# Pool-branch products of three token slots placed in the first attention slot of a decoder block

## The diff under test

The u and pooled groups of slots 2, 1 and 3, in this order, all go into the queue at tile 54 of the first attention slot. The tokens of each are loaded into the one buffer for `hT3`; `mixed` of slots 2 and 1 is written to a DRAM tensor `mxs` and read back ahead of the first output group of the slot before. F4 of slots 3 and 2 then holds only output groups; F4 of slot 1 still holds the u groups of slot 0. The folds go in 20 chunks of 1024 columns through one staging buffer each way, placed elsewhere, instead of 10 chunks of 2048 through two, and reach to tile 235. A u group may start while the VectorE chain of the group before is still running; only its last matmul waits for it.

```diff
         def fold_load(n):
-            src = w_uc[:, n * 2048:(n + 1) * 2048] if n < 2 else w_gc[(n - 2) * 128:(n - 1) * 128, :]
-            P.emit("sync", I("dma_start", out=fsv[n % 2], in_=src), writes=[t_fs[n % 2]], stream=f"fst{n % 2}")
+            m = n - 4
+            src = w_uc[:, n * 1024:(n + 1) * 1024] if n < 4 else w_gc[(m // 2) * 128:(m // 2 + 1) * 128, (m % 2) * 1024:(m % 2 + 1) * 1024]
+            P.emit("sync", I("dma_start", out=fsv, in_=src), writes=[t_fs], stream="fst0")
...
-            seq += [("wu", 0, s), ("wo", 0, s), ("wo", 1, s)] if s > 1 else [("wu", 0, s)] if s > 0 else []
+            seq += [("wo", 0, s), ("wo", 1, s)] if s > 1 else [("wu", 0, s)] if s > 0 else []
...
-        def grp_pm(g):
+        def grp_pm(g, after=None):
...
+                if after:
+                    after()
...
+            if s > 1:
+                m0 = o[(0, 0)]["mms"][0]
+
+                def first_o():
+                    P.emit("sync", I("dma_start", out=view(o_mixed, [2048], BF16), in_=mxs[(s - 1) * 128:s * 128, :]), reads=[t_mxs[s - 1]],
+                           writes=[T["mixed"]], stream="mxi")
+                    m0()
+                o[(0, 0)]["mms"][0] = first_o
+                return [o[(hf, b)] for hf in range(2) for b in range(4)]
...
-                    if fq[0].get("chain") and (dq or tile_no[0] < dq_t[0] + 2):
+                    if len(fq[0]["mms"]) == 1 and (dq or tile_no[0] < dq_t[0] + 2):
...
+                if dq and g.get("chain") and cur_g[1] == len(g["mms"]) - 1:
+                    return
...
-        for n in range(10):
-            at(2 + 12 * n, lambda n=n: fold_load(n))
-            for q in range(4):
-                at(22 + 12 * n + q, lambda n=n, q=q: fold_mul(n, q))
+        for n in range(20):
+            t0 = 1 + 8 * n if n < 4 else 33 + 13 * (n - 4)
+            at(t0, lambda n=n: fold_load(n))
+            for q in range(2):
+                at(t0 + 6 + q, lambda n=n, q=q: fold_mul(n, q))
...
-        def prep3():
-            load_small()
-            load_wu3()
-            load_hT(3)
-        at(136, prep3)
-        at(200, half_gb)
+        t_mxs = [Tok(f"mxs{i}") for i in range(3)]
+        at(3, load_small)
+        at(34, lambda: load_hT(2))
+        at(44, load_wu3)
+        at(120, half_gb)
+
+        def spill_mixed(s):
+            P.emit("sync", I("dma_start", out=mxs[s * 128:(s + 1) * 128, :], in_=view(o_mixed, [2048], BF16)), reads=[T["mixed"]],
+                   writes=[t_mxs[s]], stream="mxo")
 
         def phase3():
             fq.extend([grp_halo(g) for g in range(4)])
-            u = [grp_u(3, g, lambda: wu3, lambda: T["wu"]) for g in range(4)]
-            pm = [grp_pm(g) for g in range(4)]
-            fq.extend([u[0], u[1], pm[0], u[2], pm[1], u[3], pm[2], pm[3]])
-        at(146, phase3)
+            first = {}
+            for s, nxt in ((2, 1), (1, 3), (3, None)):
+
+                def more(nxt=nxt):
+                    if nxt:
+                        load_hT(nxt)
+                        first[nxt]["nb"] = tile_no[0] + 9
+                u = [grp_u(s, g, lambda: wu3, lambda: T["wu"], more if g == 3 else None) for g in range(4)]
+                first[s] = u[0]
+                pm = [grp_pm(g, (lambda s=s: spill_mixed(s)) if g == 3 and s < 3 else None) for g in range(4)]
+                fq.extend([u[0], u[1], pm[0], u[2], pm[1], u[3], pm[2], pm[3]])
+        at(54, phase3)
...
-                if s > 0:
+                if s == 1:
                     last_pm = f4.pop()
+                else:
+                    last_pm = None
```

More of the change, by code:

```diff
@@ L232, in build_nc @@
     hsp = dbf("hsp", [NG * 128, 1024])
+    mxs = dbf("mxs", [3 * 128, 2048])
     P = Prog()
@@ L241, in build_nc @@
                                      "pcab", "pco", "pcp", "pc1", "pc2", "fst0", "fst1", "fwr0", "fwr1", "lxr2", "lxr3", "lsm", "lwu", "lht", "rg0", "rg1", "rg2",
-                                     "lxr0", "lxr1", "lxr4", "lxr5", "lht0", "lwo0", "lwo1", "ldn0", "ldn1", "ldn2", "ldn3", "sx0", "sx1", "sx2", "sx3", "sx4", "sx5", "ldo0", "ldo1",
+                                     "lxr0", "lxr1", "lxr4", "lxr5", "lht0", "mxo", "mxi", "lwo0", "lwo1", "ldn0", "ldn1", "ldn2", "ldn3", "sx0", "sx1", "sx2", "sx3", "sx4", "sx5", "ldo0", "ldo1",
                                      "so0", "so1", "ld_g2", "ld_g1", "ld_sg"] + [f"lf{i}" for i in range(8)]
@@ L679, in build_nc @@
         mhalf = small[:, 88:92]
-        o_fs = [T0 + 16384, T0 + 24576]; o_fo = [T0 + 32768, T0 + 36864]
-        fsv = [view(o, [2048], F32) for o in o_fs]; fov = [view(o, [2048], BF16) for o in o_fo]
-        t_fs = [M.tok(o, 8192, "fs") for o in o_fs]; t_fo = [M.tok(o, 4096, "fo") for o in o_fo]
+        o_fs = T0; o_fo = T0 + 67584
+        fsv = view(o_fs, [1024], F32)
+        fov = view(o_fo, [1024], BF16)
+        t_fs = M.tok(o_fs, 4096, "fs"); t_fo = M.tok(o_fo, 2048, "fo")
         t_wub = Tok("wub"); t_wch = [Tok(f"wch{i}") for i in range(8)]
@@ L686, in fold_load @@
         def fold_load(n):
-            src = w_uc[:, n * 2048:(n + 1) * 2048] if n < 2 else w_gc[(n - 2) * 128:(n - 1) * 128, :]
-            P.emit("sync", I("dma_start", out=fsv[n % 2], in_=src), writes=[t_fs[n % 2]], stream=f"fst{n % 2}")
+            m = n - 4
+            src = w_uc[:, n * 1024:(n + 1) * 1024] if n < 4 else w_gc[(m // 2) * 128:(m // 2 + 1) * 128, (m % 2) * 1024:(m % 2 + 1) * 1024]
+            P.emit("sync", I("dma_start", out=fsv, in_=src), writes=[t_fs], stream="fst0")
         def fold_mul(n, q):
-            k = n % 2
@@ L692, in fold_mul @@
[L692 to L696, removed]
-            sl = slice(q * 512, (q + 1) * 512)
-            P.emit("dve", I("tensor_tensor", out=fov[k][:, sl].rearrange("p (k c) -> p k c", c=w_),
-                            in0=fsv[k][:, sl].rearrange("p (k c) -> p k c", c=w_), in1=gc, op=ALU.mult),
-                   reads=[t_fs[k], t_g1c], writes=[t_fo[k]])
@@ L701, in fold_mul @@
-            if q == 3:
-                if n < 2:
-                    P.emit("sync", I("dma_start", out=wub[:, n * 2048:(n + 1) * 2048], in_=fov[k]), reads=[t_fo[k]], writes=[t_wub], stream=f"fwr{k}")
-                else:
-                    P.emit("sync", I("dma_start", out=wch[(n - 2) * 128:(n - 1) * 128, 0:2048], in_=fov[k]),
-                           reads=[t_fo[k]], writes=[t_wch[n - 2]], stream=f"fwr{k}")
+            m = n - 4
+            if n < 4:
+                step, w_, k0 = 1, 512, 2 * n + q
+            else:
+                step, w_, k0 = 2, 256, (m % 2) * 4 + 2 * q
@@ new lines, in fold_mul @@
+            gc = small[:, 28 + k0:28 + k0 + step].unsqueeze(2).broadcast_to([128, step, w_])
+            sl = slice(q * 512, (q + 1) * 512)
+            P.emit("dve", I("tensor_tensor", out=fov[:, sl].rearrange("p (k c) -> p k c", c=w_),
+                            in0=fsv[:, sl].rearrange("p (k c) -> p k c", c=w_), in1=gc, op=ALU.mult),
+                   reads=[t_fs, t_g1c], writes=[t_fo])
+            if q == 1:
+                if n < 4:
+                    P.emit("sync", I("dma_start", out=wub[:, n * 1024:(n + 1) * 1024], in_=fov), reads=[t_fo], writes=[t_wub], stream="fwr0")
+                else:
+                    P.emit("sync", I("dma_start", out=wch[(m // 2) * 128:(m // 2 + 1) * 128, (m % 2) * 1024:(m % 2 + 1) * 1024], in_=fov),
+                           reads=[t_fo], writes=[t_wch[m // 2]], stream="fwr0")
@@ L1239, in build_nc, with on0 @@
             at(e, lambda idx=idx, s=s, h=h: fnq.extend(head_end(idx, s, h)))
-        for n in range(10):
-            at(2 + 12 * n, lambda n=n: fold_load(n))
-            for q in range(4):
-                at(22 + 12 * n + q, lambda n=n, q=q: fold_mul(n, q))
+        for n in range(20):
[3 more added lines that the diff above has]
+                at(t0 + 6 + q, lambda n=n, q=q: fold_mul(n, q))
+        def on0():
+            t_onS[0] = M.tok(o_onT, 4096, "onT")
+        at(255, on0)
         assert not early
```

## The computation

```python
h = rmsnorm(x, norm1_g)
u, q, k, v, gl = split(h @ w_in)          # u: 512 wide, 4 groups of 128
# pool branch: trailing mean over 2/4/8/16 tokens minus the token, per group
pooled = stack(trailing_means(u), axis=2) - ug
mixed = einsum('bsgc,gcd->bsgd', pooled, pool_w) * pool_scale
ya = mixed @ w_branch_a
# 4 heads, two softmax maps each: (p0 - lam * p1) @ v, causal, ALiBi, then RMS norm
yb = differential_attention(q, k, v, lam, lambda_init, subln_g) @ w_branch_b
g = sigmoid(gl + gate_b)                  # one gate per branch and channel
x = x + (g[0] * ya + g[1] * yb) @ w_out
x = x + square(relu(rmsnorm(x, norm2_g) @ w_ff1)) @ w_ff2
```

## Baseline

| | |
|---|---|
| time, median of 3 runs | 1648.64 us (1645.39 to 1814.97) |
| profiled execution, its own time | 1644.89 us |
| its span, slowest core | 1643.3 us (cores: 1633.5 to 1643.3) |
| TensorE busy | 1540.4 us (94%), 11981 matmuls |
| ScalarE busy | 981.9 us (60%) |
| VectorE busy | 641.1 us (39%) |
| DMA | 184.38 MB, mean 112 GB/s |
| chain that ended last | PE 72%, ACT 15%, issue 5%, DMA 4%, DVE 3% |

### One profiled run, no edit

The page is one execution under the profiler, slowest core; times in us unless marked ns, Lnnn a source line. Parts: engine busy times, 40 slices in busy tenths (PEclk is TensorE's granted clock), DMA queues, the critical chain, the costliest instruction groups (busy, mean ns, idle before and its releaser), DMA issues.

```text
span 1643.3 us, 33020 instructions; the slowest of 8 cores (1633.5 to 1643.3 us)
## 1 busy us (share of the span) xinstructions
PE 1540.4 (94%) x11981; PEld 952.6 (58%) x12112; DVE 641.1 (39%) x1160; ACT 981.9 (60%) x1399; POOL 67.6 (4%) x109
## 2 busy tenths in 40 slices
PE   5889999999999989999999998889999999999999
PEld 2445555468778877777777776534444444444444
DVE  3555655541430421322433336645542151241321
ACT  5767777789998999888888887522131040230220
POOL 0000000000000000000100001101000000000000
PEclk9999999999999999999999999999999999999999
DMA  9446666328643412334452135365380211202002
GB/s 269 133 121 145 152 153 149 103 65 193 155 108 87 99 31 59 89 93 123 108 164 78 59 110 190 118 215 190 135 288 27 90 39 52 93 11 77 27 20 71
DMA packets 60799, 184.38 MB, mean 112 GB/s; under 512 B 22544, under 2 KB 23184, under 8 KB 56720
## 3 DMA queue, kind: packets, MB, share of 16 engines
q1 hardware_dynamic: 55808, 152.77, 29.6%
q0 software_dynamic: 4832, 29.50, 9.8%
HBM read 177.13 MB, written 47.32 MB: 137 GB/s over the span
## 4 chain that ended last, share of the span: by engine, by line
PE 72%; ACT 15%; issue 5%; DMA 4%; DVE 3%; ACTq 0%; DVEq 0%; SPq 0%
PE psum L173 72%; ACT arena L173 15%; DVE arena L173 3%; DMA arena<-xkv 2%; DMA arena<-wub 1%; DMA arena<-wch 0%; ACTq L163 0%; DMA wch<-arena 0%; DVEq L163 0%; SPq L173 0%; ACT L173 0%; SPq L163 0%
## 5 line engine op out<-in xcount | busy, mean ns | idle before, releaser
L173 PE MATMUL psum<-arena 128*128 128x512 bf16 (+3 forms) x11981 | 1540.4, 286 | 99.1 <-ACT arena L173 42.0
L173 PEld LDWEIGHTS psum<-arena 128*128 128x128 bf16 x12112 | 952.6, 98 | 686.4 <-issue 158.0
L173 ACT ACTIVATE arena<-psum,arena 128x1024 bf16<-128x1024 f32 (+4 forms) x709 | 637.5, 954 | 161.6 <-PE psum L173 149.5
L173 ACT ACTIVATE arena<-psum 128x512 bf16<-128x512 f32 (+1 forms) x292 | 166.6, 594 | 374.6 <-PE psum L173 346.7
L173 DVE SCALAR_TENSOR_TENSOR arena<-psum,arena 128x512 bf16<-128x512 f32 (+1 forms) x240 | 168.7, 709 | 242.6 <-ACT arena L173 163.4
L173 ACT ACTIVATE arena<-arena 128x1 f32<-128x1 f32 (+4 forms) x314 | 172.1, 562 | 65.9 <-DMA arena<-xkv 23.2
L173 DVE COPY arena<-psum 128x1024 bf16<-128x1024 bf16 (+5 forms) x162 | 97.5, 603 | 235.6 <-PE psum L173 233.9
L173 DVE TENSOR_TENSOR arena<-arena 128x512 bf16<-128x512 f32 (+7 forms) x213 | 143.8, 687 | 87.8 <-ACT arena L173 41.4
L173 DVE TENSOR_TENSOR arena<-psum,arena 128x512 f32<-128x512 f32 x32 | 22.1, 692 | 195.4 <-PE psum L173 195.4
L173 DVE SCALAR_TENSOR_TENSOR arena<-arena,psum 128x512 f32<-128x512 f32 x64 | 43.5, 686 | 130.8 <-PE psum L173 128.6
L173 DVE TENSOR_SCALAR arena<-arena 128x1024 bf16<-128x1024 f32 (+3 forms) x123 | 61.3, 501 | 45.2 <-ACT arena L173 39.2
(11 more groups left out here) (9 smaller groups left out, 10.6 us busy)
## 6 DMA issues: line engine op xcount, KB each, us to landing
arena<-xkv SPq DMA_DIRECT2D x64, 512.0 KB, 5.0
arena<-wch SPq DMA_DIRECT2D x32, 768.0 KB, 5.1
w_b<-w POOLq DMA_DIRECT2D x32, 512.0 KB, 5.7
arena<-w_b SPq DMA_DIRECT2D x32, 512.0 KB, 9.3
arena<-x1s SPq DMA_DIRECT2D x32, 512.0 KB, 4.4
arena<-w_gc SPq DMA_DIRECT2D x8, 1024.0 KB, 13.1
arena<-xkv SPq DMA_DIRECT2D x32, 256.0 KB, 5.1
x1s<-arena POOLq DMA_DIRECT2D x32, 256.0 KB, 3.5
```

What stands on the lines that cost most here:

```text
L173: return lambda e: getattr(e, name)(*a, **k)
```

## Forecast, written ahead of the run

The prediction took ScalarE to bound the first attention slot and TensorE the later part. Its terms, -15 + 6 - 3 = -12 us, gave 1636 us, with a range of 1624 to 1647 us.

## On the chip

Run time stayed within half a per cent, down by 0.3%.

The changed kernel takes 1640.44 us against 1646.22 us for the kernel before, a ratio of 0.997 with a 95% interval of 0.996 to 0.9981. It is faster by 5.8 us; the forecast was 12 us. Over the eight cores of the profiled executions the spans fall by 6.9 us on the mean (1639.7 to 1632.8).

What follows compares the result with a forecast made beforehand.

Steps and rivals of the forecast that it cites:

- The tail loses 72 products, 15 us, and 3 us of idle time.: Later part: 72 u and pooled products leave, 15 us less; between 992 and 1080 us other filler flows without pooling chains, 3 us.
- In the first slot ScalarE is the limit.: First attention slot: ScalarE bounds it, being busy 59.80 of 61 us in the head without filler.
- A product costs 0.06 to 0.15 us there; I take 6 us for all 72.: First attention slot: price per filler product read from two heads with filler; 4 to 11 us for 72, 6 taken.
- The folds on one staging buffer ride on queues with room, about zero.: Spills, rereads and smaller folds: claimed to use queues with room, costing about zero.
- the way to the other side: First slot: 72 products and late folds on one staging buffer break the exponential pipeline, delay gates; some 8 us added, 1656 us.

## Looking back

### Why the gain was half of what was forecast

The main cause of the measured outcome: 72 filler products (the u and pooled products of two token slots) were moved out of the tail behind the attention, where TensorE is the limit and they cost 0.21 us each, into the first attention slot, where they were forecast to cost 6 us in all and where that slot grew by 11.9 us, 11.6 of it for the products (0.16 us each). TensorE has far less room there than was read. By an estimate from these figures the move itself gave about 3.5 us (72 x 0.21 less 11.6); waits that vanished gave 4.8 more and a new stall took 2.0, which adds up to the 6.3 us gained on the mean of the profiled cores from the end of that slot's first head to the end of the kernel.

- *"The tail loses 72 products, 15 us, and 3 us of idle time."* Right in the sum, 18 against 18.2: everything behind the first attention slot fell from 1033.2 to 1015.0 us on the mean of the cores. The parts fit less well. The drain and the MLP gave 13.4 us; the attention of the last slot, where the idle time was forecast to go, 1.1 us, though in windows of 73 and 70 us around it VectorE was busy 39.0 instead of 50.0 us and TensorE idle 6.0 instead of 11.7; and the attention of the slot before it 3.6 us that the forecast did not count. That the sum is so close is in part luck.
- *"In the first slot ScalarE is the limit."* Half right, and the wrong thing to conclude from. ScalarE was 98% busy, but TensorE was busy 58.74 of the same 61 us. With 20 of 64 exponentials of a head left out, ScalarE's work fell from 60.2 to 41.9 us and the head only from 61.4 to 60.8 us: the score buffer that kept its exponentials still took 2.007 us for each round of score product and exponential, two tiles. The Trainium skill, in "Perfetto Trace Analysis", section "Identifying the Most-Contended Engine", takes occupancy as a fair measure for ScalarE and names the engine with the highest as the most contended, to be optimized first; here less work for ScalarE at 98% gained 1% of the head, and the run decides.
- *"A product costs 0.06 to 0.15 us there; I take 6 us for all 72."* This is the step that failed, by its size. The first slot grew by 11.9 us on the mean (190.4 to 202.3 us from the end of its first head to the end of its last). Without the 72 products it took 188.7 us; with them, on the three cores of the changed kernel that had no TensorE wait for VectorE over 0.7 us, 200.3 us: 11.6 us for the products. A stall behind the fold multiplications, told below, adds 2.0 us on the mean, and the rest of the new arrangement gains 1.7 us (before, TensorE waited 1.5 us on the mean, up to 2.5, for the u weights there): -1.7 + 11.6 + 2.0 = 11.9.
- *Why the price.* A full tile, one block of 128 keys against 512 queries, takes 1.005 us without filler. TensorE's own products take 0.888 us of it, and a 512-column product takes 0.216 us. Only 0.117 us fit into the gap, and the tile goes to 1.106 us. A halo product of 256 columns, 0.108 us, fits and is free. Halving the columns of the 64 u products made the slot 5.3 us shorter, so the columns that do not fit are about half of the price. Of the other half a part is shown: all filler groups share one PSUM bank, and a tile in which the next u product has to wait for VectorE to empty it of a pooled one took 1.45 us. Ten more tiles per core that are 0.2 to 0.8 us too long, those among them, make some 4 us by an estimate from start times; the short tiles at the end of a head add nothing. What is left, about 2 us, lies in pauses of over 0.8 us whose cause stays open. The Trainium skill, in "TensorE: Matmul & The Clock Gate", section "Back-to-back issue gap", gives the gap between isolated matmuls as N / 2.4 GHz plus 2.5 ns, and the trace agrees: 0.216 us at 512 columns, 0.057 at 129. For streams of weight load and matmul the same section gives about 131 ns at 512 columns; these streams do not show that (the 640 products of the tail took 0.21 us each).
- *How the price was misread.* It was taken from a head with filler that seemed to last only some 2 us longer than one without, and to hold some 27 products. The heads had been cut at the first of the three copies that empty their accumulators, which comes up to 5 us ahead of the end when VectorE is idle. Cut at the last copy, that head took 63.9 us on five cores and 66.1 us on core 0, where 2.3 us of it are a pause for which the profile names no cause, against 61.4 without filler. Counted on core 0 by where they start, it holds about 21 of the 68 products, all of 512 columns; the head ahead of it holds the other 47, the 32 free halo products among them. So its price was 2.5 us for 21, 0.12 us each or 8.6 us for 72 (an estimate): that closes about half of the distance from 6 to 11.6 us, and the rest could not be read off that head.
- *"The folds on one staging buffer ride on queues with room, about zero."* Wrong on some cores, and named as the way to the other side. On core 0 VectorE waited 6.1 us for a chunk of gate weights; the eviction of a pooled product stood behind it and TensorE 5.63 us behind that, and the granted clock was 0.66 from 560 to 565 us. With the multiplications put five tiles later, TensorE's wait for VectorE in this head fell from 6.0 to 0.2 us and core 0's slot from 206.0 to 200.9 us; the time, 0.996 of the kernel before (0.9949 to 0.997), cannot be told from the 0.997 (0.996 to 0.9981) of the change. The Trainium skill, in "PSUM — Partial Sum Buffer", section "Engine vs sequencer instructions", says that VectorE's queue is strictly first in, first out; the trace agrees: the eviction began at 560.88 us, behind the multiplication that had waited until 557.86.

What holds a tile without filler at 1.005 us in the whole kernel is settled only so far: the round trip of a score buffer takes two tiles' time, and ScalarE, without a break there, starts full exponentials no closer than 0.994 us apart in any run. Either alone would hold the tile near 1 us; a run that frees both was not made.

### What to carry to other kernels

The room of an engine is the start-to-start time of its work in a tile against the tile's length, not its busy share: compare a filler's own length with the gap, and expect to pay what does not fit, and the hand-over of a shared PSUM bank on top. Before work is moved to a stage that seems to have room, take the price from tiles with and without the same kind of filler, count the products that truly lie in the stretch, and cut stages at an instruction that truly ends them. On an engine that works in order, a multiplication of data still on its way blocks all behind it, so it belongs later, as far as its buffer allows. And a run that takes work off a busy engine answers only if it frees the whole loop: with every second exponential gone, the other buffer's round trip still set the pace.

### What the runs showed of the hardware that was not expected

Taking away 18 us of ScalarE's work in a head in which it was 98% busy shortened the head by 0.6 us, as long as one of the two score buffers kept all its exponentials: its round trip took 2.007 us for two tiles. A 256-column matmul between tiles cost nothing measurable (1.005 us per tile with and without), a 512-column one 0.101 us, alike in three kernels.
